# Values projected first and block by block, condition products respread, first queries amid the output projection

**Profile.** How to read it: one execution, slowest core, us unless ns; L and a number is a source line. 1 busy time by engine, 2 the same in 40 slices (tenths; PEclk the granted TensorE clock), 3 DMA queues, 4 the chain that set the end, 5 groups by cost and what they waited for, 6 DMA issues and landing times. The chain is left out here.

```text
span 3365.1 us, 43541 instructions
## 1 busy us (share of the span) xinstructions
PE 3038.5 (90%) x15744; PEld 2414.0 (72%) x15744; DVE 2404.1 (71%) x4837; ACT 1009.5 (30%) x2009; POOL 1278.0 (38%) x1177
## 2 busy tenths in 40 slices
PE   7998899988787899979999799958999999999999
PEld 5876566655454577647666577737997999996898
DVE  6877898876757787799997766676654665656574
ACT  2312322210131222131111100024455554445543
POOL 1113677776767311266666776670000000000000
PEclk9999999999899899989999899988999999999999
DMA  9667999999999866699999999994561555552353
GB/s 379 220 235 262 380 409 403 402 409 409 384 380 377 337 244 227 246 398 387 409 399 409 378 409 409 409 406 160 183 223 55 170 184 172 183 168 94 109 184 103
DMA packets 271269, 984.64 MB, mean 293 GB/s; under 512 B 31360, under 2 KB 32128, under 8 KB 270800
## 3 DMA queue, kind: packets, MB, share of 16 engines
q0 software_dynamic: 168512, 616.97, 47.1%
q1 hardware_dynamic: 100960, 361.15, 30.3%
q10 hardware_dynamic: 1584, 3.75, 0.3%
HBM read 980.69 MB, written 1.05 MB: 292 GB/s over the span
## 5 line engine op out<-in xcount | busy, mean ns | idle before, releaser
L264 PE MATMUL bank<-hT,ring 128*128 128x256 f32 x3872 | 878.1, 385 | 15.2 <-ACT hT L842 7.4
L264 PEld LDWEIGHTS bank<-hT,ring 128*128 128x128 f32 x3872 | 745.2, 194 | 154.6 <-issue 41.2
L388 POOL DMA_INDIRECT gring<-in_expert_u,idx x512 | 604.2, 1180 | 286.1 <-issue 145.7
L388 POOL DMA_INDIRECT gring<-in_expert_v,idx x512 | 594.4, 1161 | 266.4 <-issue 146.0
L507 PE MATMUL bank<-gring,dg 128*128 128x512 f32 x1012 | 536.7, 676 | 165.8 <-DMA gring<-in_expert_v,idx 133.6
L1258 DVE CUSTOM_DVE_ANT_0 gring<-gring,t_tok 128x1024 f32<-128x1024 f32 x512 | 603.0, 1222 | 40.8 <-DMA gring<-in_expert_u,idx 33.2
L1557 DVE TENSOR_TENSOR wl<-ring,wr 128x1024 fp32r<-128x1024 f32 x309 | 377.9, 1224 | 246.6 <-ACT wr L1552 244.6
L507 PEld LDWEIGHTS bank<-gring,dg 128*128 128x128 f32 x1012 | 211.2, 217 | 431.5 <-issue 383.8
L1229 DVE SCALAR_TENSOR_TENSOR x<-gring,wts,x 128x1024 f32<-128x1024 f32 x259 | 332.7, 1284 | 247.6 <-DMA gring<-in_expert_v,idx 186.2
L1561 PE MATMUL bank<-hr,wr 128*128 128x258 f32 (+1 forms) x1512 | 430.0, 284 | 1.5 <-DVE hl L2003 0.7
L1552 ACT ACTIVATE wr<-ring 128x1024 fp32r<-128x1024 f32 x309 | 325.3, 1056 | 340.9 <-PE bank L1563 318.5
(11 more groups left out here) (318 smaller groups left out, 3869.2 us busy)
## 6 DMA issues: line engine op xcount, KB each, us to landing
ring<-in_stream SPq DMA_DIRECT2D x679, 512.0 KB
t_tok<-in_ada POOLq DMA_DIRECT2D x72, 512.0 KB, 5.5
gring<-in_ada POOLq DMA_DIRECT2D x72, 512.0 KB, 5.4
gring<-in_expert_u,idx POOLq DMA_INDIRECT x512
gring<-in_expert_v,idx POOLq DMA_INDIRECT x512
na_bias_sb<-in_na_bias POOLq DMA_DIRECT2D x1, 4096.0 KB, 15.3
x<-in_x SPq DMA_DIRECT2D x2, 512.0 KB, 4.3
gs<-in_cond ACTq DMA_DIRECT2D x2, 512.0 KB, 5.9
```

What stands on the lines that cost most here:

```text
L264: last = pe.matmul(out, w[:, k * P:(k + 1) * P], act_T[:, k, :], start=(k == 0), stop=(k == KD - 1))
L388: pool.indirect_dma_start(out=gring[:, N % GR, :], out_offset=None, in_=table, in_offset=bass.IndirectOffsetOnAxis(ap=idx[:, b, 4 * (Q % 3 ...
```

**Starting point.**

| what | us |
|---|---|
| median of 3 runs | 3361.45 (3360.94 to 3362.94) |
| the profiled execution, its own time | 3366.85 |
| span of the profile | 3365.1 |
| PE busy | 3038.5 (90%) |
| DVE busy | 2404.1 (71%) |
| ACT busy | 1009.5 (30%) |
| POOL busy | 1278.0 (38%) |

**Task.**

```python
for layer in range(DEPTH):                    # first model, DEPTH = 2
    h = rms_norm(x, norm1_g[layer])
    dq, dk, dv, fq, fk, fv, ff, ga, gb = split(h @ w_in[layer])
    merged = sigmoid(ga) * (diff_attention(dq, dk, dv) @ w_diff_o) + sigmoid(gb) * (forgetting_attention(fq, fk, fv, ff) @ w_fox_o)
    x = x + merged @ w_out[layer]
    x = x + peer_ffn(rms_norm(x, norm2_g[layer]), w_query[layer], sub_keys[layer], expert_u[layer], expert_v[layer])

for layer in range(DEPTH):                    # second model
    mod_l = silu(c) @ ada_w[layer] + ada_b[layer]          # 9 * 1024 values, for the tokens
    mod_c = silu(c_ctx) @ ada_w[layer] + ada_b[layer]      # 9 * 1024 values, for the context
    # half_ffn, mixer, half_ffn on x with mod_l; the same on ctx with mod_c as far as it is needed:
    # the context's last use is the mixer of layer 1 (its shift and scale, no gate)
```

**Patch.** The values' weights (`vv`) come first in `PLAN`, and their projection is done for all eight units of the first token block before the second block, `dq` and `dk` after it; in layer 1 two of the eight units are done ahead of the last sum of layer 0's gather phase. The output projection's second block is interrupted for the transposes and the queries of two heads of the first block (of 128 columns each, in their own banks), and VectorE normalizes and routes block 0, head 0 ahead of adding the second block's output. The condition's tiles are spread over three stages: 48 ahead of the first gather phase, 64 ahead of the second (16 of these for the context alone), and 48 for the tokens alone during the second model's second and third feed-forwards, through three buffers and another load of the condition; 16 tiles are so loaded twice. Products are 96, 112 and 48 in place of 144 and 144. The gather stream waits at its 11th row for the output projection.

```diff
-        ("dq", 4), ("dk", 4), ("vv", 8), ("fq", 4), ("fk", 4), ("gt", 16), ("mo", 8), ("ou", 8), ("wq", 16))]
+        ("vv", 8), ("dq", 4), ("dk", 4), ("fq", 4), ("fk", 4), ("gt", 16), ("mo", 8), ("ou", 8), ("wq", 16))]
...
+ADA = ([(0, i, (LAT, CTX)) for i in range(48)],
+       [(0, i, (LAT, CTX)) for i in range(48, 72)] + [(1, i, (LAT, CTX)) for i in range(24)] +
+       [(1, i, (CTX,)) for i in range(24, 40)])
+ADA_LATE = [(1, i, (LAT,)) for i in range(24, 72)]
...
+                    if n == 10:
+                        pool.wait_ge(unit_done, used(f"ou{L}", 7))
...
+        def pe_v(pe, L, b, ks):
+
+            for k in ks:
+                w = slot(pe, f"vv{L}", k)
+                for c in range(2):
+                    last = pe.matmul(bank[4 + 2 * b + c][:, :], hT[:, k, b * P:(b + 1) * P], w[:, c * 512:(c + 1) * 512],
+                                     start=(k == 0), stop=(k == KD - 1))
+                if b:
+                    last.then_inc(unit_done, 1)
+            if b == 0 and KD - 1 in ks:
+                last.then_inc(vv_first, 1)
...
                 z = 2 * L
                 if L == 0:
                     pe_transposes(pe, 0, 0)
+                    pe_normed(pe, 0, 0)
+                pe_v(pe, L, 0, range(2 if L else 0, KD))
                 pe_transposes(pe, z, 1)
-                pe_normed(pe, z)
+                pe_normed(pe, z, 1)
+                pe_v(pe, L, 1, range(KD))
                 for t in range(8):
...
-                for k in range(KD):
-                    w = slot(pe, f"vv{L}", k)
-                    for b in range(NB):
-                        for c in range(2):
...
-                        if b and k == 3:
-                            pe_transposes(pe, z + 1, 0)
...
+                pe_out(pe, L, 0, range(KD))
+                pe_out(pe, L, 1, range(4))
+                pe_transposes(pe, z + 1, 0)
+                pe_out(pe, L, 1, range(4, 6))
+                pe_normed(pe, z + 1, 0)
+                for t in range(2):
+                    pe_query_half(pe, L, t, 0)
+                pe_out(pe, L, 1, range(6, KD))
+                pe_scores(pe, L, 0, 0)
+                for t in range(2, 2 * EARLY_HEADS):
+                    pe_query_half(pe, L, t, 0)
+                pe_scores(pe, L, 1, 0)
                 pe_transposes(pe, z + 1, 1)
-                pe_normed(pe, z + 1)
+                pe_normed(pe, z + 1, 1)
                 for h in range(PH):
                     for t in (2 * h, 2 * h + 1):
-                        if t >= 2:
+                        if t < 2 * EARLY_HEADS:
+                            pe_query_half(pe, L, t, 1)
...
+                if L + 1 < DEPTH:
+                    pe_normed(pe, z + 2, 0)
+                    pe_v(pe, L + 1, 0, range(2))
                 pe_sum(pe, L, QUADS - 1)
...
                 for i in range(2):
                     act.activation(cond[i], cond[i], ACT.Silu).then_inc(silu_done, 1)
+                for b in range(NB):
+                    act.wait_ge(*((unit_done, used(f"vv{L}", 7)) if b else (vv_first, L + 1)))
+                    act.activation(v_tok[:, b, 512:1024], bank[4 + 2 * b + 1][:, :], ACT.Copy).then_inc(v_eva, 1)
...
                 dve.wait_ge(silu_done, 2 * (L + 1))
-                dve_ada(dve, L, 22)
+                for b in range(NB):
+                    dve_ada(dve, L, 5)
+                    dve.wait_ge(*((unit_done, used(f"vv{L}", 7)) if b else (vv_first, L + 1)))
+                    dve.tensor_copy(v_tok[:, b, 0:512], bank[4 + 2 * b][:, :]).then_inc(v_evd, 1)
+                dve_ada(dve, L, 8 + 2 * L)
...
-                    dve_ada(dve, L, 1)
-                left = NMOD * KD - dve_at[0]
-                dve_ada(dve, L, left - left // 2)
+                    dve_ada(dve, L, min(2, len(ADA[L]) - dve_at[0]))
+                assert dve_at[0] == len(ADA[L])
...
-                    if b == 0:
-                        dve_ada(dve, L, left // 2)
                     dve_norm_evac(dve, z + 1, one["norm2_g"][:, L], [b])
-                dve_mods(dve, L)
-                dve.wait_ge(row_in, 16 * (L + 1))
-                for b in range(NB):
+                    dve.wait_ge(row_in, 16 * (L + 1))
...
-                dve_route_first(dve, L, 0, 0)
-                dve_route_second(dve, L, 0, 0)
+                    if b == 0:
+                        dve_mods(dve, MOD_PARTS[L])
+                        dve_route_first(dve, L, 0, 0)
+                        dve_route_second(dve, L, 0, 0)
...
+            pool.wait_ge(sp_used, split_before["up1"])
+            pool.dma_start(lat_ada[:, 3, :], io["cond"][LAT]).then_inc(lat_cond_in, 16)
+            for i, (layer, t, _) in enumerate(ADA_LATE):
+                if i >= 3:
+                    pool.wait_ge(lat_ada_used, i - 2)
+                pool.dma_start(lat_ada[:, i % 3, :], io["ada"][layer * NMOD * KD + t]).then_inc(lat_ada_full[i % 3], 16)
...
                 dve_low(dve, s0 + 2 * m + 5)
+                if F in (1, 2) and 4 <= m < 20:
+                    dve_lat_ada(dve, m - 4 + 32 * (F - 1))
...
                     dve_low(dve, s0 + 48 + d)
+                if F == 1 and d < 16:
+                    dve_lat_ada(dve, 16 + d)
```

More of the change, by code:

```diff
@@ L42 @@
 TAIL = 30
+EARLY_HEADS = 2
 LAT, CTX = 0, 1
@@ L59, with ada_products @@
          ("mkv", "mkv", 2, False), ("mwo", "mwo", 8, True), ("up3", "up11", 44, True), ("dn3", "dn11", 22, True)]
+ADA = ([(0, i, (LAT, CTX)) for i in range(48)],
+       [(0, i, (LAT, CTX)) for i in range(48, 72)] + [(1, i, (LAT, CTX)) for i in range(24)] +
+       [(1, i, (CTX,)) for i in range(24, 40)])
+ADA_LATE = [(1, i, (LAT,)) for i in range(24, 72)]
+ADA_AT = (0, len(ADA[0]))
+def ada_products(u):
+    return sum(len(cs) for _, _, cs in (ADA[0] + ADA[1])[:u])
 JOBS1 = (0, 24)
@@ L118, in route_at, with scored_at @@
     return min(2 * h + 2, 2 * PH - 1)
+def scored_at(b, h):
+    return 2 * b + h if h < EARLY_HEADS else 2 * h + b
 def program(nc, io, place):
@@ L357, in gpsimd @@
                         pool.wait_ge(x_in[b], 16)
-                for i in range(NMOD * KD):
-                    u = L * NMOD * KD + i
+                for i, (layer, t, _) in enumerate(ADA[L]):
+                    u = ADA_AT[L] + i
                     if i >= 4:
-                        pool.wait_ge(ada_used, 2 * (u - 3))
-                    pool.dma_start(ada_w[u % 4], io["ada"][u]).then_inc(ada_full[u % 4], 16)
+                        pool.wait_ge(ada_used, ada_products(u - 3))
+                    pool.dma_start(ada_w[u % 4], io["ada"][layer * NMOD * KD + t]).then_inc(ada_full[u % 4], 16)
                 for n in range(8 * QUADS):
@@ L483, in tiles1, with score_bank @@
             return (b + 1) * (1 if n < 8 else 2)
-        def pe_scores(pe, L, h):
-            pe.wait_ge(wq_ev, 16 * L + 2 * h + 2)
-            for b in range(NB):
-                if h:
-                    pe.wait_ge(sc_ev, 16 * L + 2 * (h - 1) + b + 1)
-                for c in range(2):
-                    last = pe.matmul(bank[6 + b][:, c * P:(c + 1) * P], qkT[:, 2 * h + c, b * P:(b + 1) * P],
-                                     one["keysT"][:, L, c, :], start=True, stop=True)
-                last.then_inc(sc_mm, 1)
+        def score_bank(b, h):
+            return bank[h if h < EARLY_HEADS and b == 0 else 6 + b]
@@ new lines, in pe_scores @@
+        def pe_scores(pe, L, h, b):
+            if h < EARLY_HEADS and b == 0:
+                pe.wait_ge(wq_half_ev, 2 * EARLY_HEADS * L + 2 * h + 2)
+            else:
+                pe.wait_ge(wq_ev, 16 * L + 2 * h + 2)
+                if h:
+                    pe.wait_ge(sc_ev, 16 * L + scored_at(b, h - 1) + 1)
+            for c in range(2):
+                last = pe.matmul(score_bank(b, h)[:, c * P:(c + 1) * P], qkT[:, 2 * h + c, b * P:(b + 1) * P],
+                                 one["keysT"][:, L, c, :], start=True, stop=True)
+            last.then_inc(sc_mm, 1)
@@ new lines, in pe_out @@
+        def pe_out(pe, L, b, ks):
+            for k in ks:
+                w = slot(pe, f"ou{L}", k)
+                if b == 0:
+                    pe.wait_ge(mg_d, 24 * L + 3 * k + 3)
+                for c in range(2):
+                    last = pe.matmul(bank[4 + 2 * b + c][:, :], mergedT[:, k, b * P:(b + 1) * P],
+                                     w[:, c * 512:(c + 1) * 512], start=(k == 0), stop=(k == KD - 1))
+                if b:
+                    last.then_inc(unit_done, 1)
+            if b == 0:
+                last.then_inc(ou_first, 1)
@@ new lines, in pe_query_half @@
+        def pe_query_half(pe, L, t, b):
+            n = 2 * EARLY_HEADS * L
+            if b:
+                pe.wait_ge(xo, 4 * L + 4)
+                pe.wait_ge(wq_half_ev, n + 2 * EARLY_HEADS)
+                if t >= 2:
+                    pe.wait_ge(wq_ev, 16 * L + t - 1)
+            else:
+                pe.wait_ge(xo, 4 * L + 2)
+                if t >= 2:
+                    pe.wait_ge(wq_half_ev, n + t - 1)
```

(124 more changed lines are left out.)

40 lines of the change are left out of this document (11 added, 29 removed).

**Effect.** About level: a run takes 0.27% less time than it did.

The changed kernel takes 3352.84 us (median of 11 runs, 3349.01 to 3355.74), the kernel before 3361.11 us beside it (11 runs): ratio 0.9973, 95% interval 0.9964 to 0.9982. That is 8 us less, where 30 were forecast. The two profiled executions lie 12.8 us apart (spans 3365.1 and 3352.3), because that of before was one of its longer runs (3366.85 us against a median of 3361.45); so the traces are used for where time goes, the ratios for how much.

The account below looks back on a forecast made before the run. TensorE and VectorE were taken to set the pace before each gather phase, the DMA engines within it. Terms 3 + 15 + 15 - 3 = 30 us gave 3332 us, range 3316 to 3352.

Parts of the forecast that it names:

- What bounds the phase: Gather phase: bounded by the DMA engines (share 0.99, 389 GB/s), so an earlier first gather moves the whole phase forward.
- The proviso: Condition on the gather phase moving forward with an earlier first gather: that nothing else holds it.
- Layer 0's start, 3 us: Before layer 0's first logits: 18 condition tiles instead of 22 save about 10 us, products starting some 7 us later; 3 us gained.
- Layer 1's start, nothing: Before layer 1's first logits: 20 tiles behind the same delay may lose 2 us, roughly paid back by values started early.
- The early route, 19 us raw: Output projection: routing block 0 ahead of the second block's end can begin near 277 instead of 296.38, 19 us earlier.
- So I keep 15 us in each layer.: Gather phases: of 19 us, 15 kept per layer, as second-block queries start some 8 us later and the 12-row ring waits.
- What the early values cost: End of layer 0's gather phase: values started ahead of the last sum were counted only as a gain, roughly repaying 2 us.
- The late products, 3 us lost: Second model's feed-forwards: 48 condition products move in, the 16 in the down projection bringing VectorE close to TensorE's pace; 3 us lost.
- The route to a slower kernel: Second model's feed-forwards: if slack is unusable, 48 products (59 us) lie bare on the path, giving 3387 us; chance of slower 0.08.

**Why the prediction missed.**

The main cause: the change made the first route (the choice of the experts for the first head), and so the first gathers, some 20 us earlier in each layer, but left the work that uses the gathered rows where it was in ScalarE's and TensorE's programs. The first exponential stood behind the queries of head 2, the first Gelu behind those of head 3, the first weighted sum behind those of head 4, and these queries could only start after VectorE had routed and then added the second block's output. VectorE waited 10.57 and 7.24 us for ScalarE, the row ring filled, and the gather stream stood 18.01 us at its 17th row. The first 13 rows were gathered some 25 us earlier than in the kernel before, the 17th only 8.4 us. So 8 us were gained where 30 were forecast.

Four kernels show it, two orders with two places of the route. With the order of the change the kernel took 0.9973 of the time before, and 0.9955 with the route put back late, so there the early route gave nothing. With ScalarE's and TensorE's programs put in the order that the early rows need, through all eight heads, it took 0.9931, and 0.9958 with the route put back late. So the new order gains only with the early route, and the early route only with the new order. The gain from 0.9973 (0.9964 to 0.9982) to 0.9931 (0.9914 to 0.9947), some 14 us, is clear of the intervals; those of 0.9931 and 0.9958 overlap a little, though no run of one kernel lies among the other's. The 14 us are about two thirds of the 22 us that were missed; no run recovers the rest.

Point by point:

- *What bounds the phase.* The prediction had the gather phase bounded by the DMA engines, so that an earlier first gather moves the whole of it "as long as nothing else holds it". The proviso decided. Of the 16 us lost at the 17th row only 5 came back by the last (8.4 to 13.2 us). With the programs reordered the lead stayed near 20 us or above for most of the phase. Over its last 111 rows, with the DMA engines full (share 0.98), it fell by 9.4 us to 16: there more bytes were moved (an estimate of 68.6 MB against 65.5, from rate and time), so the prediction's view of the phase holds for that stretch.
- *Layer 0's start, 3 us: fewer condition tiles ahead of the forget gate, worth 10, less 7 for products that start later.* It gave 4.7 us at the output projection (243.12 to 238.41), and 2.9 to 4.8 us over all seven kernels that have this start. Right; the products started 9.4 us later (24.94 to 34.36).
- *Layer 1's start, nothing: a stall of 2 us, paid back by the values begun early.* The net was 1.3 us (7.5 us of lead at the output projection, 6.2 at the last sum of layer 0), but of two larger terms that nearly cancel, so the nothing was luck. From the last sum to the gate's product TensorE took 57.0 us in place of 67.9, by the values begun ahead of it; VectorE's tiles ahead of the gate, 20 where there had been 22, then held it for 9.46 us. With 16 tiles there the idle time was 0.54 us, but 4.14 us came back as a wait in the output projection.
- *The early route, 19 us raw.* Right: the first gather's lead less that of the output projection was 20.2 us in layer 0 and 19.5 in layer 1.
- *"So I keep 15 us in each layer."* This step failed. It priced one wait, that of the 12-row ring for TensorE's first sum, at about 4 us. The wait that came first was the ring's for dot products that VectorE could not make because ScalarE's program had not reached the first exponential and Gelu. In the profiles, less the lead at the output projection, 3.7 and 2.0 us were left at the 17th row and 8.5 and 4.5 at the last. At the last sum of layer 0 it was 1.5 us, and at the first product of the second model, behind layer 1, 6.3. The sum's place was real too: moving ScalarE's work alone gave back the whole gain (ratio 1.000), as ScalarE then waited for dot products, TensorE for ScalarE (4.39 and 5.17 us), and the ring for the sum.
- *What the early values cost, which the prediction put at nothing.* At the end of layer 0's phase the last Gelu stood behind ScalarE's norm for these values: from the last dot product to the last sum it took 8.5 us in place of 3.4. So 5.1 us of layer 0's lead went there; without that some 6.6 us in place of 1.5 would have been left of the early route, by an estimate. This is read from the two traces; no run undid it.
- *The late products, 3 us lost.* The second model took 1.1 us more in the profile, and 0.8 to 3.3 us more over the seven kernels that have these products: right in size. VectorE went from 76.57 to 100.73 of 130 us in a down projection without holding TensorE up. The route to a slower kernel, 48 products bare on the path, did not occur.

The terms as measured in the profiles, 4.7 + 1.5 + 1.3 + 6.3 - 1.1, make 12.7 of the 12.8 us between the two spans; the medians have 8.3. (The forecast's 30 us taken from 3361.45 are 3331 us, not 3332.)

The Trainium skill, page "ScalarE: Activation LUTs", section "What ACT_TABLE_LOAD costs", measures 1283 ns for a load, the same for every set. The trace agrees: 1.28 us ahead of the first exponential and again ahead of the first Gelu, so 2.6 of VectorE's 17.8 us of waiting were loads; the rest was place in the program. The same section adds a drain of about 1380 ns to each switch, and there the trace differs: the activation ahead of the first load ended at 302.47 and the exponential began at 303.79, 1.32 us later, the load included.

Open: which bytes fall into the end of layer 0's phase when the order is mended, what the last Gelu's place cost in time, and how much of the change's 0.27% is the early values alone.

**What to carry to other kernels.**

A stage that is started earlier is worth only what its consumers can take up: for every engine that handles its output, find the place of the first such instruction in that engine's program, and what stands ahead of it; and when work is moved up ahead of a stage's last step, ask what of that step now stands behind it. When a producer moves up, the consumers on all engines move with it or the buffers between them fill; moving one engine's share alone can be worse than none, as it was here. And when one engine comes to a gate sooner, the other engine's work ahead of it has to shrink by as much: in layer 1 TensorE's way to the forget gate became 10.8 us shorter, VectorE's tiles ahead of it went from 22 to 20, and a stall of 0.42 us became 9.46.

**What the runs showed of the hardware.**

Splitting a query projection into two token blocks cost TensorE next to nothing here: two units for 128 tokens took 3.73 us, one unit for 256 tokens 3.62 us, at a granted clock of 1.00 in both stretches. These are the rows of PE in the changed kernel:

```profile
263.31 3.73 PE L564 MATMUL bank<-hT,ring 128*128 128x128 f32 x32
...
314.04 3.62 PE L285 MATMUL bank<-hT,ring 128*128 128x256 f32 x16
```
